# Longer runs in the weights' layout, feed-forward copies one pass earlier, gates' stores behind the first loads

**Profile.** How to read it: one execution, slowest core, us unless ns; L and a number is a source line. 1 busy time by engine, 2 the same in 40 slices (tenths; PEclk the granted TensorE clock), 3 DMA queues, 4 the chain that set the end, 5 groups by cost and what they waited for, 6 DMA issues and landing times.

```text
span 1139.2 us, 20857 instructions; the slowest of 8 cores (1121.7 to 1139.2 us)
## 1 busy us (share of the span) xinstructions
PE 1021.1 (90%) x6764; PEld 527.6 (46%) x6876; DVE 585.1 (51%) x926; ACT 676.1 (59%) x1515; POOL 91.8 (8%) x150
## 2 busy tenths in 40 slices
PE   3899777996779899999899789989899999999996
PEld 1455543443445555445446444444455444444442
DVE  4453777834746363353536666157446754372004
ACT  4664666753678756664457846546458963565334
POOL 1102000110000000001101001100000000000000
PEclk9998977998889999999999899999899999999999
DMA  9999996798794548379999968977773324358431
GB/s 208 228 198 123 181 193 125 140 184 173 158 183 114 109 106 196 99 194 240 238 234 201 265 168 219 207 240 253 260 251 127 112 89 190 111 174 307 148 112 74
DMA packets 64680, 203.16 MB, mean 178 GB/s; under 512 B 10370, under 2 KB 13232, under 8 KB 53408
## 3 DMA queue, kind: packets, MB, share of 16 engines
q0 software_dynamic: 44352, 145.94, 56.3%
q1 hardware_dynamic: 20224, 55.90, 15.8%
HBM read 206.87 MB, written 49.48 MB: 225 GB/s over the span
## 4 chain that ended last, share of the span: by engine, by line
PE 56%; DMA 13%; ACT 11%; issue 9%; DVE 8%; SPq 1%; ACTq 0%; DVEq 0%; POOL 0%; POOLq 0%
PE p_PB L899 14%; PE p_PB L1155 11%; PE p_PA L905 10%; PE p_PA L899 10%; DMA s_ring<-wts 4%; DMA s_xs<-y 3%; PE p_PA L1055 2%; DMA s_ring<-copies 2%; PE p_PA L1155 2%; DVE p_PA L1797 2%; ACT s_P L1323 2%; DMA mvo<-s_tCB 2%; PE p_PA L1018 2%; DMA copies<-s_ring 2%; ACT s_tCB L1461 1%
## 5 line engine op out<-in xcount | busy, mean ns | idle before, releaser
L899 PE MATMUL p_PB<-s_hnB,s_ring 128*128 128x512 bf16 x988 | 230.8, 385 | 6.7 <-DVE s_acc L1834 3.0
L1155 PE MATMUL p_PB<-s_ring,s_hid 128*128 128x512 bf16 x871 | 204.0, 382 | 5.5 <-ACT s_hid L1463 1.7
L899 PEld LDWEIGHTS p_PB<-s_hnB,s_ring 128*128 128x128 bf16 x1024 | 99.9, 99 | 121.0 <-issue 11.8
L1461 ACT ACTIVATE s_tCB<-p_PB 128x512 f32<-128x512 f32 (+1 forms) x160 | 82.2, 513 | 98.0 <-PE p_PB L899 94.8
L1155 PEld LDWEIGHTS p_PB<-s_ring,s_hid 128*128 128x128 bf16 x896 | 86.5, 99 | 101.4 <-issue 9.0
L899 PE MATMUL p_PA<-s_UV,s_ring 128*128 128x512 bf16 x532 | 124.2, 388 | 3.8 <-DVE s_UV L1548 1.5
L1834 DVE TENSOR_TENSOR s_acc<-s_acc,p_PB 128x512 f32<-128x512 f32 x84 | 56.8, 685 | 132.1 <-PE p_PB L1155 132.0
L905 PE MATMUL p_PA<-s_ring,s_mixT 128*128 128x512 bf16 x497 | 115.4, 386 | 7.5 <-DMA s_ring<-copies 3.4
L1463 ACT ACTIVATE s_hid<-s_tCB 128x512 bf16<-128x512 f32 x128 | 80.6, 630 | 12.6 <-ACT s_tCB L1461 1.1
L899 PEld LDWEIGHTS p_PA<-s_UV,s_ring 128*128 128x128 bf16 x544 | 53.3, 100 | 68.7 <-issue 10.7
L905 PEld LDWEIGHTS p_PA<-s_ring,s_mixT 128*128 128x128 bf16 x512 | 50.0, 99 | 67.8 <-issue 13.7
(11 more groups left out here) (245 smaller groups left out, 1417.7 us busy)
## 6 DMA issues: line engine op xcount, KB each, us to landing
s_ring<-copies POOLq DMA_DIRECT2D x60, 1024.0 KB, 6.8
s_ring<-wts POOLq DMA_DIRECT2D x50, 1024.0 KB, 19.5
copies<-s_ring POOLq DMA_DIRECT2D x27, 1024.0 KB, 19.7
s_xt<-xh SPq DMA_DIRECT2D x16, 512.0 KB, 9.5
y<-s_acc SPq DMA_DIRECT2D x14, 512.0 KB, 6.6
s_xs<-xh SPq DMA_DIRECT2D x12, 512.0 KB, 9.7
s_gbc<-gpost SPq DMA_DIRECT2D x12, 512.0 KB, 11.9
y<-s_xt SPq DMA_DIRECT2D x12, 512.0 KB, 3.8
```

Source lines behind the costliest of these rows:

```text
L899: m = mm(out[:, 0:n], lhsT=w[:, kc, oc * 128:(oc + 1) * 128], rhs=src[:, kc, c0:c0 + n], start=(kc == 0), stop=(kc == 7))
L1155: m = mm(out[0:r, :], lhsT=hidden(g)[:, (8 * c + kc) % 12, ti * 128:ti * 128 + r], rhs=w[:, kc, :], start=(kc == 0 and (c == 0 or not whol ...
L1461: activation(out=tCB[:, 0:n], in_=PB.of["up", g, c, j][:, 0:n], func=AF.Relu).then_inc(*up("relu", g, c, j))
```

**Old kernel.**

| | before |
|---|---|
| median of 3 executions | 1141.51 us |
| lowest | 1139.95 us |
| the profiled execution | 1140.34 us |
| its span, slowest core (core 0) | 1139.2 us |
| spans of the other cores | 1121.7 to 1129.6 us |
| mean granted TensorE clock, core 0 | 0.955 |
| TensorE busy | 1021.1 us, 90% |
| VectorE, ScalarE, GpSimd busy | 585.1, 676.1, 91.8 us |
| moved by DMA | 203.16 MB |
| HBM read, written | 206.87 MB, 49.48 MB |

**Reference program.**

```python
def reference(...):
    q, k, v, u = in_proj(rms_norm(xp, g_mix_pre[l]), w_in[l])          # 1024 -> 5 x 512
    a = band_attn_prompt(q, k, v, att_rel_bias[l])
    c = conv_branch(u_ext, w_dw[l], b_dw[l], conv_ln_g[l], conv_ln_b[l])
    xp = xp + rms_norm(merge_out(a, c, g_attn_out[l], g_conv_out[l], w_out[l]), g_mix_post[l])
    mk, mv = mem_kv(mem_prompt, g_mem_kv[l], w_mem_k[l], w_mem_v[l])
    xp = xp + rms_norm(mem_attn(rms_norm(xp, g_mem_pre[l]), mk, mv, w_mem_q[l], w_mem_o[l]), g_mem_post[l])
    xp = xp + rms_norm(sq_relu_mlp(rms_norm(xp, g_ffn_pre[l]), w_ffn_up[l], w_ffn_down[l]), g_ffn_post[l])
```

**Patch.** The layout of the weights in DRAM puts four groups of 128 rows side by side in place of two, so that one run of a partition is 8 KB of float32 and not 4 KB. The stores of the feed-forward blocks (`up`, `dn`) into `copies` are made when group 0 loads them, not when group 1 does; group 1 then loads all 16 from `copies`. The stores of the first blocks come after all five first loads and the loads of the caches. The orders of steps on all four engines are new lists.

```diff
 TURNS = {
-    "PE": [(4, 8), (0, 23), (4, 3), (0, 2), (4, 2), (0, 2), (4, 3), (0, 1), (3, 8), (4, 2), (0, 2), (4, 3), (0, 2),
-           (4, 2), (0, 2), (4, 2), (0, 3), (4, 1), (5, 3), (0, 2), (5, 4), (0, 2), (5, 4), (0, 2), (5, 2), (0, 11),
...
+    "PE": [(4, 8), (0, 23), (4, 3), (0, 2), (4, 2), (0, 2), (4, 3), (0, 1), (4, 2), (3, 8), (4, 3), (0, 3), (4, 2),
+           (0, 3), (4, 2), (0, 2), (4, 1), (5, 3), (0, 1), (5, 4), (0, 2), (5, 4), (0, 2), (5, 5), (0, 14), (5, 3),
...
 def keep_at(w):
 
-    return EARLY if w in ("q", "k", "v") or w[:2] in ("dn", "up") else 0
+    return EARLY if w in ("q", "k", "v") else 0
 
...
-PIECE = 2
+PIECE = 4
...
                     if kept(g, w):
                         pending.append(entry)
-                    for held in [x for x in pending if BLOCKS.index(x) + 2 <= BLOCKS.index(entry)]:
+                    for held in [x for x in pending if max(NSLOT - 1, BLOCKS.index(x)) + 2 <= BLOCKS.index(entry)]:
                         keep(held)
...
             weights(BLOCKS[:NSLOT])
             caches_to_transpose()
+            for entry in list(pending):
+                keep(entry)
             weights(BLOCKS[NSLOT:NSLOT + 2])
             caches()
             weights(BLOCKS[NSLOT + 2:])
```

More of the change, by code:

```diff
@@ L372 @@
 TURNS = {
[35 rows of a table removed]
-    "ACT": [(4, 9), (0, 21), (4, 1), (0, 1), (4, 2), (0, 1), (4, 5), (0, 1), (3, 4), (4, 3), (0, 5), (4, 4), (0, 8),
[30 rows of a table removed]
-    "DVE": [(0, 7), (4, 11), (0, 18), (4, 2), (0, 2), (4, 4), (0, 1), (3, 8), (4, 3), (0, 1), (4, 2), (0, 2), (4, 2),
[29 rows of a table removed]
[35 rows of a table added]
+    "ACT": [(4, 9), (0, 21), (4, 1), (0, 1), (4, 2), (0, 1), (4, 5), (0, 1), (3, 4), (4, 7), (0, 12), (5, 3), (0, 1),
[29 rows of a table added]
+    "DVE": [(0, 7), (4, 11), (0, 18), (4, 2), (0, 2), (4, 4), (0, 1), (4, 1), (3, 6), (4, 1), (3, 1), (4, 1), (3, 1),
[30 rows of a table added]
 }
```

**Predicted.** TensorE was taken to bound most of the kernel (busy 1021 of 1139 us), with reachable slack where DMA engines are crowded early. The sum was 1141.5 - 2.5 - 1 - 3 - 3 + 2 = 1134 us, range 1121 to 1146.

**Effect.** Slower: a run takes 0.51% more time than it did.

The changed kernel took 1145.3 us (median of 7 executions, 1144.59 to 1147.15) beside 1139.95 us for the kernel before in the same comparison: a ratio of 1.0051, with a 95% interval of 1.0034 to 1.0068. It is slower, by half a per cent, where 1134 us had been forecast. In some executions the cores of one die show a lower granted clock and the kernel takes longer; the ratios and intervals leave these out, and so do the medians of experiments 3 to 5.

What follows compares the result with a forecast made beforehand.

Steps and rivals of the forecast that it cites:

- Longer runs of the weights: At the start, longer runs give back a tenth of a weight block's 25.83 us landing time, gaining 2.5 us.
- The stores of the gates and the feed-forward blocks: Gates' stores leaving the crowded start gain 1 us; feed-forward blocks read from copies gain 3 us from 620 to 760.
- added stores: From 480 to 620 us, more stores in the first feed-forward pass may lose 2 us.
- The strongest way to slower: First feed-forward pass: 16 stores hold ring slots, 1.5 us of each shows, kernel takes 1160 us; no separate chance given.
- 130 to 200 us: In this stretch, less crowded DMA engines may give back 3 of TensorE's 21.3 idle us.
- 1141.5 us: Time of the whole kernel before the change, from which the forecast's gains and losses were counted.

Runs made afterwards that it cites:

- experiments 3 to 5: Changed kernel with old step orders, 1152.1 us; kernel before with only the new orders, 1132.4 us; changed kernel with 4 KB runs for three weight blocks, 1130.8 us.

**Why the prediction was wrong.**

**Longer runs of the weights.** The prediction counted them as a gain of 2.5 us at the start. They were the main cause of the slowdown: with runs of 4 KB in place of 8 KB, and everything else of the change kept, the kernel took 1123.2 us and not 1145.3, 22 us less. This is the step that failed, in sign and in size. It was argued from the landing times of a block from the weights (19.5 us) and of a bf16 copy (6.8 us), which differ in their bytes and in what else is under way as well. With nothing but the run's length changed, the weights' packets on one core went from 224 to 446 ns while their number halved, and a block landed in 20.0 us with long runs and in 20.8 with short ones. So next to nothing was to be had. The price was paid by transfers that the change doesn't touch: the convolution's input for the third group of frames goes in runs of 1,088 bytes on another queue of the same DMA engines, and for each such packet 1.3 to 1.6 of the weights' packets pass, long or short (nearly one for one if packets of 4 bytes are counted). It took 20.7 us in place of 12.3, TensorE waited 9.0 us for it as a mean of the cores (1.6 with short runs), and its granted clock was 0.85 over the 70 us around the wait on the core that ended last. That the DMA engines change queues by packet is also what the Trainium skill states ("DMA: Bandwidth & Descriptors", "Queues, rings and completion order"), and the packet counts fit it. With 4 KB runs for only the three weight blocks that load beside this input, the kernel took 1130.8 us: they account for 14 of the 22 us.

**The start.** The other 6 to 7 us of the long runs are lost in the first 209 us. There two of the loads of input frames on the same small queue (512 KB each, runs of 4 KB) landed in 21.5 us and not 16.2 as a mean of the cores, and one of 24.08 us stands in the chain of waits. That it is these loads that cost the time was not tried by itself and is argued from the trace.

**The stores of the gates and the feed-forward blocks.** The prediction gave them a gain of 1 and 3 us, and took off 2 us that added stores were to cost from 480 to 620 us. The sign was right and the size too small: with short runs, moving both kinds of stores took the kernel from 1132.4 to 1123.2 us, 9.2 us (5.4 us as a mean of the cores in the profiled executions). The place of the cost was wrong. The added stores are issued from 264 to 545 us on the core that ended last, and the stretch from 480 to 620 us has 3.5 stores where it had 7. What it lost, 8.6 us of TensorE's busy time as a mean of the cores, it lost for the most part to the long runs: with short ones it lost 1.4. Measured at the same amount of TensorE work, the two moves together gained 0.8 us up to 209 us, where only the gates' stores have moved, lost 1.1 us from there to 499 us, and gained 6.1 us from 551 us to the end. From 620 to 760 us TensorE was busy for 130.1 us before, for 132.9 with the new orders alone and for 134.5 with the stores moved too (short runs, means of the cores), so 1.6 us there are the stores'. With long runs, the feed-forward part alone was worth 1.3 us (1146.6 us without it, 1145.3 with it), hardly more than the spread of the executions. The strongest way to slower, stores that hold ring slots, did not come about: with the stores in the first pass and long runs, no core shows a wait of TensorE for a ring block. (Its price, 1134 + 2 + 24, counts the 2 us twice; the terms give 1158 us.)

**130 to 200 us.** Three of 21.3 idle us were to come back from less crowded DMA engines. They did not: on core 7 TensorE is busy for 47.23 us there after and 48.09 before, and as means of the eight cores for 48.9 and 48.1. With the new orders alone it is 51.3 us and with the whole change in short runs 51.6, so the orders brought the 3 us and the long runs took most of it away.

**The orders of steps.** The prediction gave them no term at all. They were worth about 8 us beside the long runs (1152.1 us with the old orders, 1145.3 with the new), and by themselves brought 1132.4 us against 1137.84, a ratio of 0.9977 whose interval (0.9943 to 1.0012) includes no change. A sum that leaves out the largest part of a diff is no sum of the diff.

**Where the sum began.** It began from 1141.5 us, the median of three executions. Thirteen later ones have a median of 1137.84 us, and from there the same terms give 1130 us, further from what was measured.

**Why the total looked harmless.** About 5 us from the orders and 9 us from the stores, less 22 us for the long runs, leaves the kernel 8 us slower by these medians; in the direct comparison, with another set of executions of the kernel before, it is 5 us. Two gains hid most of one large loss.

**What to carry to other kernels.**

- Longer runs in a bulk stream can have a second price: here the length of a packet set how long each small packet on another queue waited for its turn. Before lengthening them, look for small transfers that stand in a chain of waits while the bulk stream runs, and weigh packets in front of them, not bytes.
- If a change has several parts and the sum is near zero, run it without each part. Here one part undone turned 0.5% slower into 1.3% faster than before.
- The layout can be chosen block by block: short runs only for those loads that pass beside an urgent small transfer gave back more than half of the loss.

**What was not expected of the hardware.**

- The time of a converting float32 to bf16 packet follows the bytes that it reads: a median of 173 ns for 4,096 and 324 ns for 8,192, and a bf16 packet of 8,192 bytes, read and written, took 309. Doubling the run saved 6% by these medians. By the total of all weights' packets on core 0, with their waiting, it saved 3% (about 247 to 240.6 us of 16 engines).
- While the convolution's input was under way, the packets of the two queues passed nearly one for one, whether the weights went in runs of 8 KB (841 to 838) or of 4 KB (895 to 827), packets of 4 bytes counted. With runs of 2 KB it was two for one (1586 to 804).
- A wait in one place cost more than itself. Between the kernel with short runs for three blocks and the one without, TensorE's idle time differs by 7.9 us (107.9 and 115.8), its busy time for the same work by another 2.4 us, and the ungranted share of the clock times the span by 4.7 us (40.6 and 45.3), means of the eight cores in one execution each. Between short runs everywhere and long runs everywhere it is 11.0 us of idle time, 6.4 us of busy time and 9.0 us of ungranted clock (36.3 and 45.3).
